# Encoder trunk on 8 cores: zero halves moved from the queries to the keys, and a new order of the attention's small steps

### What is the reference?

```python
def chunk_band_attention(h, w_q, rel_table, w_o, k_band, v_band, valid):
    q = (h @ w_q).reshape(bsz, nc, CHUNK, ATTN_HEADS, HEAD_DIM)          # 16 heads of 64
    s = jnp.einsum('bcqhd,bckhd->bchqk', q, k_band).astype(jnp.float32)
    s = s * (HEAD_DIM ** -0.5) + relative_bias(rel_table)[None, None]
    s = jnp.where(valid[None, :, None, None, :], s, NEG_INF)
    p = jax.nn.softmax(s, axis=-1).astype(h.dtype)
    o = jnp.einsum('bchqk,bckhd->bcqhd', p, v_band).reshape(bsz, seq, D_MODEL)
    return o @ w_o

def reference(...):
    h = x                                          # (4, 4096, 1024)
    for layer in range(4):
        if layer < 2:
            m = gmlp_spatial_gating(rms_norm(h, g[0]), ...)
        else:
            if layer == 2:                         # one K and V for layers 2 and 3
                k_band, v_band, valid = shared_kv_band(h, kv_norm_g, w_k, w_v)
            m = chunk_band_attention(rms_norm(h, g[0]), ...)   # own chunk of 64 and 8 before it
        h = h + rms_norm(m, g[1])
        f = jnp.square(jax.nn.relu(rms_norm(h, g[2]) @ w_up[layer])) @ w_down[layer]
        h = h + rms_norm(f, g[3])
```

### What was edited?

The tile of keys becomes two, one for each head of a pair, each with zeros in the other head's rows; the queries become one tile, evicted in one ScalarE operation. Keys of layer 2 are evicted in halves by ScalarE and VectorE, and stored and loaded as halves of 64 rows. In the plan of a head, V stands directly behind the S of three steps later, MLP pieces stand behind V, and behind N; the projections of queries and keys move to the heads' ends, the keys' one pair earlier than before. The last three items begin their mixer 2 positions earlier. In the first item, one slab load and the casts to memory that stood behind `gmul` are placed later.

```diff
--- before.py
+++ after.py
@@ -164,30 +164,30 @@
     if g == 1:
         out = [(start, ("gains", k))] + out
     x = value_steps(k) if l == 2 else []
-    x += [(("q", k, 0), 0.2)]
+    x.append((("q", k, 0), 1.0))
     if l == 2:
-        x.append((("k", k, 0), 0.6))
-    x += [(("S", k, 0), 0.3), (("S", k, 1), 0.3), (("S", k, 2), 0.3)]
-    if l == 2:
-        x.append((("stk", k, 0), 0.0))
+        x += [(("k", k, 0), 1.0), (("k", k, 1), 0.5), (("stk", k, 0), 0.0)]
+    x += [(("S", k, 0), 1.0), (("S", k, 1), 1.0), (("S", k, 2), 1.0)]
     for n in range(80):
-        p = n // 10
-        if n % 10 == 2 and p < 7:
-            x.append((("q", k, p + 1), 0.3))
-            if l == 2:
-                x.append((("k", k, p + 1), 0.3))
+        p, at = n // 10, n % 10
         if n + 3 < 80:
-            x.append((("S", k, n + 3), 0.7 if n % 5 else 0.9))
-        x.append((("V", k, n), 0.2))
-        if n % 5 == 4:
-            x.append((("N", k, n // 5), 0.1))
-        if l == 2 and n % 10 == 4 and p < 7:
+            x.append((("S", k, n + 3), 0.5 if at % 5 == 0 else 1.0))
+        x.append((("V", k, n), 0.0))
+        if at == 9 and p < 6:
+            x.append((("ldp", k, p + 2), 0.0))
+        if at == 2 and l == 2 and p < 7:
             x.append((("stk", k, p + 1), 0.0))
-        if n % 10 == 9 and p < 6:
-            x.append((("ldp", k, p + 2), 0.0))
+        if at % 5 == 4:
+            x.append((("N", k, n // 5), 0.7))
+        if at == 4 and p < 7:
+            x.append((("q", k, p + 1), 0.7))
+        if at == 9 and l == 2 and p < 6:
+            x.append((("k", k, p + 2), 0.7))
+        elif at == 9:
+            x[-1] = (x[-1][0], 1.7)
     out += spread(x, start + 7.8, last)
     out += [(last + 0.1, ("turn", k, t)) for t in range(4)]
-    return out + norm_out(k, last + 2.5, 3.2)
+    return out + norm_out(k, last + 2.3, 3.1)
 
 
 def mixer_steps(k, start):
@@ -195,7 +195,7 @@
         return gmlp_steps(k, start, 46.0)
     if k == 10:
         return halo_steps(start - 1.0, 24.5) + attention_steps(k, 21.5, 45.5)
-    return attention_steps(k, start, 44.5)
+    return attention_steps(k, start - 2.0 if k > 14 else start, 45.2)
 
 
 def slabs_of(step):
@@ -264,9 +264,9 @@
         plan += early.get(at, [])
         plan.append(step)
         plan += behind.get(at, [])
-        plan += [("mld", n) for n in {("v", 0, 1, 3): (2,), ("u", 0, 5): (3,), ("u", 0, 7): (4, 5)}.get(step, ())]
-        if step[0] in ("gmul", "out") and step[1] == 0:
-            plan.append(("cast", 12 + DIRECT + step[2] + (4 if step[0] == "out" else 0)))
+        plan += [("mld", n) for n in {("v", 0, 1, 3): (2,), ("u", 0, 7): (3, 4, 5)}.get(step, ())]
+        if step[0] == "out" and step[1] == 0:
+            plan += [("cast", 12 + DIRECT + 2 * step[2]), ("cast", 13 + DIRECT + 2 * step[2])]
     return plan, uses, begun
 
 
@@ -357,14 +357,14 @@
     bsz = U[:, 17408:18432]
     ones = U[:, 18432:18560]
 
-    KTp = [U[:, i * 1024:(i + 1) * 1024] for i in range(2)]
-    VPp = [U[:, 2048 + i * 520:2568 + i * 520].rearrange("p (w d) -> p w d", w=4) for i in range(2)]
-    vown = U[:, 3088:7248].rearrange("p (a t d) -> p a t d", a=8, t=4)
-    Rbp = [U[:, 7248 + i * 2560:9808 + i * 2560].bitcast(F32).rearrange("p (h x) -> p h x", h=2) for i in range(2)]
-    qT = [[U[:, 12368 + (2 * i + j) * 512:12880 + (2 * i + j) * 512] for j in range(2)] for i in range(2)]
-    PT = [U[:, 14416 + i * 512:14928 + i * 512] for i in range(NPT)]
-    stmp = [U[:, 16464 + i * 1024:17488 + i * 1024].bitcast(F32) for i in range(NSTMP)]
-    ob = U[:, 18512:22608].rearrange("p (t d) -> p t d", t=4)
+    KTp = [[U[:, (2 * i + j) * 1024:(2 * i + j + 1) * 1024] for j in range(2)] for i in range(2)]
+    VPp = [U[:, 4096 + i * 520:4616 + i * 520].rearrange("p (w d) -> p w d", w=4) for i in range(2)]
+    vown = U[:, 5136:9296].rearrange("p (a t d) -> p a t d", a=8, t=4)
+    Rbp = [U[:, 9296 + i * 2560:11856 + i * 2560].bitcast(F32).rearrange("p (h x) -> p h x", h=2) for i in range(2)]
+    qT = [U[:, 14416 + i * 512:14928 + i * 512] for i in range(2)]
+    PT = [U[:, 15440 + i * 512:15952 + i * 512] for i in range(NPT)]
+    stmp = [U[:, 17488 + i * 1024:18512 + i * 1024].bitcast(F32) for i in range(NSTMP)]
+    ob = U[:, 19536:23632].rearrange("p (t d) -> p t d", t=4)
 
     PS = nc.alloc_psum_tensor("PS", [128, 4096], F32)
 
@@ -574,7 +574,10 @@
                     _, k, p = step
                     g = where(k)[1]
                     sp.wait_ge(*a_k.at(k, p))
-                    sp.dma_start(out=k_d[g, p], in_=KTp[p % 2][:, 512:1024]).then_inc(k_out[p % 2], 16)
+                    sp.wait_ge(*d_k.at(k, p))
+                    for h in range(2):
+                        rows = slice(64 * h, 64 * h + 64)
+                        sp.dma_start(out=k_d[g, p, rows, :], in_=KTp[p % 2][h][rows, 512:1024]).then_inc(k_out[p % 2], 16)
                     k_stores[p % 2] += 1
                 if kind == "ldp":
                     _, k, p = step
@@ -584,13 +587,15 @@
                         pk, pp = (k, p - 2) if p > 1 else (k - 1, p + 6)
                         sp.wait_ge(*p_V.at(pk, 10 * pp + 9))
                         sp.wait_ge(*d_bias.at(pk, 10 * pp + 9))
-                    sp.wait_ge(k_out[b], 16 * (4 * (k - 9) if l == 2 else 20))
+                    sp.wait_ge(k_out[b], 32 * (4 * (k - 9) if l == 2 else 20))
                     for half in range(2):
                         if p == 0:
                             sp.wait_ge(v_out[half], 16 * (k - 9 if l == 2 else 5))
-                    sp.dma_start(out=KTp[b][:, 0:512], in_=k_d[g - 1, p]).then_inc(m_kt[b], 16)
-                    if l == 3:
-                        sp.dma_start(out=KTp[b][:, 512:1024], in_=k_d[g, p]).then_inc(m_kt[b], 16)
+                    for h in range(2):
+                        rows = slice(64 * h, 64 * h + 64)
+                        sp.dma_start(out=KTp[b][h][rows, 0:512], in_=k_d[g - 1, p, rows, :]).then_inc(m_kt[b], 16)
+                        if l == 3:
+                            sp.dma_start(out=KTp[b][h][rows, 512:1024], in_=k_d[g, p, rows, :]).then_inc(m_kt[b], 16)
                     sp.dma_start(out=Rbp[b].rearrange("p h x -> p (h x)"), in_=rb_d[l - 2, p]).then_inc(m_rb[b], 16)
                     sp.dma_start(out=VPp[b].rearrange("p w d -> p (w d)"), in_=v_d[g - 1, :, p, :]).then_inc(m_va[b], 16)
                 if kind == "turn":
@@ -761,11 +766,11 @@
                     w = xslab(k, kind, p // 2)[:, :].rearrange("p (kc n) -> p kc n", kc=8)
                     b = single[step]
                     if kind == "q":
-                        claim(b, (a_q, (k, p)), (d_q, (k, p)))
+                        claim(b, (a_q, (k, p)))
                         i = mm8(bank(b), lambda kc: w[:, kc, tcol(p % 2)], lambda kc: hnX[:, kc, :])
                         i.then_inc(*p_q.tick(k, p))
                     else:
-                        claim(b, (a_k, (k, p)))
+                        claim(b, (a_k, (k, p)), (d_k, (k, p)))
                         i = mm8(bank(b), lambda kc: w[:, kc, tcol(p % 2)], lambda kc: actT[:, kc, :])
                         i.then_inc(*p_k.tick(k, p))
                 if kind == "S":
@@ -773,18 +778,18 @@
                     p, h2, f = n // 10, n % 10 // 5, n % 5
                     if n % 10 == 0:
                         pe.wait_ge(*a_q.at(k, p))
-                        pe.wait_ge(*d_q.at(k, p))
                         if where(k)[0] == 2:
                             pe.wait_ge(*a_k.at(k, p))
+                            pe.wait_ge(*d_k.at(k, p))
                         loads = pairs[k, p]
                         early = min(loads, 16)
-                        pe.wait_ge(m_kt[p % 2], 16 * (early + 2 * (loads - early)))
+                        pe.wait_ge(m_kt[p % 2], 32 * (early + 2 * (loads - early)))
                     claim(single[step], (d_bias, (k, n)))
                     c = 0
                     for w, ta, tb in FILLS[f]:
                         m = tb - ta + 1
-                        i = pe.matmul(bank(single[step])[:, c * 128:(c + m) * 128], lhsT=KTp[p % 2][:, tcol(w)],
-                                      rhs=qT[p % 2][h2][:, ta * 128:(tb + 1) * 128], start=True, stop=True)
+                        i = pe.matmul(bank(single[step])[:, c * 128:(c + m) * 128], lhsT=KTp[p % 2][h2][:, tcol(w)],
+                                      rhs=qT[p % 2][:, ta * 128:(tb + 1) * 128], start=True, stop=True)
                         c += m
                     i.then_inc(*p_S.tick(k, n))
                 if kind == "V":
@@ -888,21 +893,21 @@
                 if kind == "k":
                     _, k, p = step
                     act.wait_ge(*p_k.at(k, p))
+                    act.wait_ge(*d_set.at("binit"))
                     if k_stores[p % 2]:
-                        act.wait_ge(k_out[p % 2], 16 * k_stores[p % 2])
+                        act.wait_ge(k_out[p % 2], 32 * k_stores[p % 2])
```

(27 more changed lines are left out.)

### What did one profiled run look like?

The page is one execution under the profiler, slowest core; times in us unless marked ns, Lnnn a source line. Parts: engine busy times, 40 slices in busy tenths (PEclk is TensorE's granted clock), DMA queues, the critical chain, the costliest instruction groups (busy, mean ns, idle before and its releaser), DMA issues.

```text
span 3454.2 us, 59708 instructions; the slowest of 8 cores (3438.9 to 3454.2 us)
## 1 busy us (share of the span) xinstructions
PE 3157.0 (91%) x17968; PEld 1507.5 (44%) x17968; DVE 1826.6 (53%) x4408; ACT 1404.2 (41%) x2399; POOL 89.6 (3%) x184
## 2 busy tenths in 40 slices
PE   4699999998999999999988989899898989889898
PEld 2244444444444444444444444444444444444443
DVE  3435454544445444454365566555657566666741
ACT  2324242423242424232454554544545364554531
POOL 1000000000000000000000000000000000000000
PEclk8899999999999999999999999999999999999999
DMA  9997787989796868687856868678675564647443
GB/s 205 185 232 229 190 230 189 227 201 235 177 238 165 232 182 236 173 233 198 253 178 157 241 166 228 192 180 242 180 219 175 168 220 150 233 146 232 155 153 122
DMA packets 222819, 686.44 MB, mean 199 GB/s; under 512 B 56688, under 2 KB 82544, under 8 KB 219760
## 3 DMA queue, kind: packets, MB, share of 16 engines
q1 hardware_dynamic: 212496, 589.80, 55.1%
q0 software_dynamic: 10016, 92.81, 17.6%
HBM read 699.74 MB, written 140.59 MB: 243 GB/s over the span
## 4 chain that ended last, share of the span: by engine, by line
PE 64%; DMA 10%; DVE 9%; ACT 8%; issue 7%; DVEq 1%; ACTq 0%; SPq 0%; POOL 0%; POOLq 0%
PE PS L667 21%; PE PS L684 20%; PE PS L697 19%; DVE U L1097 5%; ACT U L912 5%; DMA h_kept<-h 2%; PE PS L706 2%; ACT hs L845 2%; ACT junk L818 1%; DMA w_half<-mslot 1%; PE PS L786 1%; PE PS L807 1%; DMA xslot<-w 1%; DMA h<-x 1%; DMA w_half<-xslot 1%
## 5 line engine op out<-in xcount | busy, mean ns | idle before, releaser
L697 PE MATMUL PS<-mslot,hidT 128*128 128x512 bf16 x4608 | 1102.5, 380 | 7.3 <-DMA mslot<-w 7.1
L684 PE MATMUL PS<-hnM,mslot 128*128 128x512 bf16 x4608 | 1082.7, 381 | 5.3 <-DMA mslot<-w_half 3.3
L684 PEld LDWEIGHTS PS<-hnM,mslot 128*128 128x128 bf16 x4608 | 442.6, 98 | 491.4 <-issue 15.6
L697 PEld LDWEIGHTS PS<-mslot,hidT 128*128 128x128 bf16 x4608 | 439.8, 98 | 463.1 <-issue 12.9
L1097 DVE TENSOR_TENSOR U<-PS,U 128x512 f32<-128x512 f32 (+3 forms) x1024 | 461.0, 486 | 134.9 <-PE PS L786 94.4
L912 ACT ACTIVATE U<-U 128x512 bf16<-128x512 f32 x640 | 401.3, 629 | 261.8 <-DVE U L1097 233.8
L868 ACT ACTIVATE rtmp<-PS 128x512 bf16<-128x512 f32 x576 | 341.2, 592 | 367.1 <-PE PS L684 349.3
L1034 DVE TENSOR_TENSOR hidT<-rtmp 128x512 bf16<-128x512 bf16 x576 | 237.5, 423 | 423.9 <-ACT rtmp L868 418.5
L818 ACT ACTIVATE junk<-PS 128x512 bf16<-128x512 f32 (+1 forms) x216 | 159.5, 738 | 514.9 <-PE PS L697 289.4
L667 PE MATMUL PS<-xslot,actT 128*128 128x512 bf16 x1472 | 337.5, 383 | 23.9 <-DMA xslot<-w 16.7
L807 PE MATMUL PS<-U 128*128 128x65 bf16 x2560 | 181.4, 194 | 124.0 <-ACT U L912 92.2
(11 more groups left out here) (67 smaller groups left out, 1842.9 us busy)
## 6 DMA issues: line engine op xcount, KB each, us to landing
mslot<-w_half SPq DMA_DIRECT2D x552, 512.0 KB, 6.2
xslot<-w_half SPq DMA_DIRECT2D x212, 512.0 KB, 6.3
w_half<-w POOLq DMA_DIRECT2D x140, 512.0 KB, 8.1
U<-rb SPq DMA_DIRECT2D x64, 640.0 KB, 5.9
h_kept<-h SPq DMA_DIRECT2D x56, 512.0 KB, 8.0
h<-h_kept SPq DMA_DIRECT2D x56, 512.0 KB, 9.2
mslot<-w POOLq DMA_DIRECT2D x24, 512.0 KB, 16.3
w_half<-mslot SPq DMA_DIRECT2D x24, 512.0 KB, 20.3
```

The costliest lines, as they stand in the source:

```text
L684: i = pe.matmul(bank(upbank[k, j]), lhsT=w[:, kc, tcol(j % 2)], rhs=hnM[:, kc, :], start=(kc == 0), stop=(kc == 7))
L697: i = pe.matmul(bank(b), lhsT=hidT[:, j, tcol(t)], rhs=w[:, jj % 4, :], start=(j == 0), stop=(j == 31))
```

### How fast was the old version?

| | before |
|---|---|
| median of 3 runs | 3455.38 us (3452.59 to 3537.49) |
| profiled execution, its own time | 3455.77 us |
| its span on the slowest core (all: 3438.9 to 3454.2 us) | 3454.2 us |
| TensorE matmuls busy | 3157.0 us (91%) |
| VectorE busy | 1826.6 us (53%) |
| ScalarE busy | 1404.2 us (41%) |
| granted clock of TensorE, mean | 0.986 |
| TensorE's wait for slabs cast by DMA, first 200 us | 24.0 us in 2 waits, longest 16.7 us |
| idle before L807 (values product), until ScalarE's exponentials, whole span | 92.2 us in 114 waits |
| idle before L807, until VectorE's normalisation, whole span | 31.8 us in 19 waits |

### What was expected?

TensorE, busy for 91% of the span, was taken as the bound. Waits of 20 us (normalisation), 5.0 us (queries) and 25 us (exponentials) were to go, 50 us in all: 3455 - 50 = 3405 us, range 3370 to 3440.

### What happened to the run time?

Run time went down by 1.8%.

The changed kernel took 3388.36 us (median of 5 runs, 3387.38 to 3395.14) where the kernel before took 3452.97 us on the same chip: a ratio of 0.9818, 95% interval 0.9803 to 0.9832, so 1.8% or about 65 us less. The profiled execution took 3394.65 us. In some executions, of either kernel, some of the chip's cores show a lower granted clock and the time is several per cent longer; the times and ratios from here on leave those executions out.

The account below looks back on a forecast made before the run.

Parts of the forecast that it names:

- the scores' wait for the queries: Attention layers, 1850 to 3400 us: scores wait 5.0 us for VectorE's half of the queries; all 5.0 us to go.
- the 75.6 us put down to ScalarE's exponentials: Values product, 1850 to 3400 us: waits 75.6 us for the exponentials; a third, 25 us, to go.
- lighter VectorE: Layer 3 loses VectorE's query eviction, 22 us of work; with more room for the last items, 25 us less exponential wait.
- longer stretch: Attention of the last items gets more room; together with less VectorE work, 25 us off the wait for exponentials.
- the 26.9 us beside them: Values product, 1850 to 3400 us: waits 26.9 us for VectorE's normalisation of a head; 20 us to go.
- projections behind a normalisation would hide its latency: Heads' ends: projections of 8 matmuls behind each normalisation take away 20 of the 26.9 us.
- the opening would win nothing: Opening waits 24.0 us for weight slabs; moved casts free the queue, but DMA engines are full: no net gain.
- The way to the other side: Fewer pieces between scores: exponential wait grows 38 us, eating the normalisation's gain; opening's MLP stalls 20 us; 3488 us.

### Why was the prediction right or wrong?

The main cause: the projections of queries and keys now stand behind a head's last values product, where TensorE used to idle until VectorE had normalised that head and freed the bank for the next. At the 80 head ends that got a projection the wait went from 80.7 us to 1.0 us; at the 40 others, which got only MLP pieces, it was 34.6 us and is 36.1 us. With the projections alone moved there and all else as before, the kernel took 3389.16 and 3391.2 us beside 3450.07 us of the kernel before; the full change took 3388.36 us, 0.9818 of its time.

**The size and the range held.** Forecast were 3405 us in a range of 3370 to 3440 us and most likely a change within 2%; measured was 3388.36 us, 1.8% less. Between 1850 and 3400 us the values product and the scores' wait for the queries idled 107.5 us before; 50 us were forecast to go, and 65.2 us did (42.3 us are left). That the sum came near is in part luck: half of it was booked for causes that gave almost nothing, and the cause that gave nearly all was priced at 20 us.

**The step that failed: the 75.6 us put down to ScalarE's exponentials were read as a wait for exponentials held up by a loaded VectorE.** The prediction took a third of them away, for a lighter VectorE and a longer stretch for the last items' attention. They are the same wait as the 26.9 us beside them, which name VectorE's normalisation. In the trace before, 122 of 128 heads wait at their first values product, for 116.7 us of 124.0 us in all, and in 101 of the waits that name an exponential two more exponentials than needed were done; the product starts 0.25 us behind the normalisation's end. The profile names the releaser that came last in time, and an exponential that this product did not need came 0.16 us after the normalisation.

**A lighter VectorE gave next to nothing.** With the zeros on the keys' side and one query eviction, but the old order, the kernel took 3470.1 us, 1.0058 (1.0038 to 1.0078) of the time before. In layer 3, where 22 us of VectorE's work had gone, the values product still waited 56.7 us (61.9 before). The new order without the new eviction took 3384.88, 3385.78 and 3410.2 us, a ratio of 0.9834 (0.9768 to 0.9901). VectorE's busy 45.35 of 60 us in a window with heads in it, from which the prediction argued, said that it was used a lot, not that anyone waited for the part that was taken away.

**The longer stretch gave nothing.** With the attention's start and end positions of before, the changed kernel took 3376 to 3384 us, a ratio of 0.9795 (0.9766 to 0.9823), not slower than the full change. So the 25 us that were booked for the lighter VectorE and the stretch did not come from them.

**The projections were priced too low.** That projections behind a normalisation would hide its latency was right, but they were given 20 us of the 26.9 us that name it. In the whole trace the wait at the heads' first products went from 116.7 to 39.4 us, and to 52.5 us with the projections alone moved. A projection is 8 matmuls and 1.89 us long, and before, a head's end cost TensorE 0.96 us on average (116.7 / 122); one of them covers a head's end wholly, as at 2202.50 us in the trace after. Their place is what counts: in the changed kernel, but with the projections evenly apart behind the third product of each head, the time was 3455.92 and 3463.68 us, and with both together in the middle of each pair's first head 3475.89 us.

**The small terms.** All 5.0 us of the scores' wait for the queries were to go; VectorE's part went, but the scores now wait 2.9 us for ScalarE, which evicts the whole. That the opening would win nothing came true: 124.66 us busy in the first 200 us against 124.69, and 25.7 us of waits for slabs against 24.0. The way to the other side, fewer pieces between scores with half as much wait for exponentials again, and a stall of 20 us in the opening, did not show. The sum had no term for the transposes: their wait for the input scaled by ScalarE grew from 95.2 to 108.0 us and gives 12.8 us of 75.9 us back. The longer stretch brings it: without the stretch the changed kernel has 91.3 us there as a mean over its cores, with it 106.8 us (kernel before: 87.6 us).

**What stays open:** why the new eviction in the old order costs 0.6%. Its waits of the values product are 129.8 - 124.0 = 5.8 us longer, of some 20 us: 5.2 us less in layer 3 and 11.0 us more in layer 2, where VectorE evicts keys in place of queries. The rest is not placed. In the new order it costs nothing that was measured (0.9818 with it, 0.9834 without). Not tried was a second bank for the products, so that the next head need not wait for the normalisation at all. And 40 head ends still have no projection, with 36.1 us of wait.

### What carries over to other kernels?

When an accumulator is handed from one group to the next through another engine, find the first instruction of each group and put the largest independent piece of TensorE's work right before it, not somewhere between the groups. Where a wait has several conditions, count whether the one that the profile names had long been met for this instruction, and measure the distance to the ends of the others. Compare it with waits whose releaser is beyond doubt: a named one that ended closer than that cannot have released it. Before a cost on another engine is taken off, see whether it stands in the queue at the moment when somebody waits.

### What did the runs show of the hardware that was not expected?

From the end of VectorE's normalisation to the start of the product that it frees pass 0.25 us, in 102 of 120 waits of the trace before within 0.01 us and never less; the others go up to 0.42 us. From the end of an exponential to the product that truly waits for it pass 0.14 us. The two distances told the true releaser from the named one. The Trainium skill ("Perfetto Trace Analysis", section "DVE / Act Engine Instruction (TENSOR_ADD, Activation, etc)") places the spread of a semaphore's update to all engines after the end that the profiler reports; the trace agrees in that no product starts before the end of what it waits for: the distance is 0.25 us behind VectorE and 0.14 us behind ScalarE. And the placing of two operations of 1.89 us in each pair decided over 85 us: the changed kernel took 3388.36 us, and the same with its projections in the middle of the pair's first head 3475.89 us.
